# A flag read into VectorE's register ahead of the second eight, instead of at the branch that uses it

**Profiler page.** One profiled execution on the slowest core, in us unless ns is written; L12 is line 12 of the kernel. 1 busy time (PEld: TensorE's weight loads), 2 busy tenths in 40 slices (PEclk: granted clock), 3 DMA queues, 4 the chain that ended last, 5 costly groups with the idle time before them and its releaser, 6 DMA issues. The chain is left out here.

```text
span 3086.2 us, 48404 instructions
## 1 busy us (share of the span) xinstructions
PE 2954.9 (96%) x17512; PEld 2367.0 (77%) x17512; DVE 2240.9 (73%) x3277; ACT 1630.5 (53%) x2923; POOL 279.6 (9%) x673
## 2 busy tenths in 40 slices
PE   6999999999999999999999999999978899999899
PEld 5888888888878887777777888888756667777687
DVE  8888887766576758889879665535278999887553
ACT  5343422232364546777769534222288898888410
POOL 0000000000000001001100000000022442333100
PEclk8999999999999999999999999999979999999899
DMA  4434422257764523111127334332651111112774
GB/s 123 125 106 118 152 81 68 69 177 252 212 178 138 177 96 117 32 29 56 46 64 233 101 119 137 99 126 73 158 115 42 25 39 22 29 39 58 151 218 137
DMA packets 375234, 334.66 MB, mean 108 GB/s; under 512 B 97274, under 2 KB 328186, under 8 KB 368972
## 3 DMA queue, kind: packets, MB, share of 16 engines
q1 hardware_dynamic: 368676, 294.73, 33.4%
q0 software_dynamic: 5600, 36.51, 3.5%
q10 hardware_dynamic: 720, 0.31, 0.0%
HBM read 212.84 MB, written 108.68 MB: 104 GB/s over the span
## 5 line engine op out<-in xcount | busy, mean ns | idle before, releaser
L325 ACT ACTIVATE s_mx_w_hi<-s_mx_raw 128x512 fp32r<-128x512 f32 x224 | 138.5, 628 | 309.4 <-PE p_oa_acc L678 238.2
L678 PE MATMUL p_oa_acc<-s_h_a_hi,s_mx_w_hi 128*128 128x512 f32 x744 | 291.7, 392 | 10.7 <-DVE s_h_a_lo L420 9.4
L678 PE MATMUL p_oa_acc<-s_h_a_hi,s_mx_w_lo 128*128 128x512 f32 x744 | 290.6, 391 | 0.0
L678 PE MATMUL p_oa_acc<-s_h_a_lo,s_mx_w_hi 128*128 128x512 f32 x744 | 290.4, 390 | 0.0
L1794 DVE TENSOR_TENSOR_SCAN s_st_prod<-s_st_soft,s_st_prod 128x512 f32<-128x512 f32 x192 | 234.6, 1267 | 8.4 <-ACT s_st_soft L1721 7.6
L1721 ACT ACTIVATE s_st_soft<-p_st_z 128x512 f32<-128x512 f32 (+3 forms) x320 | 153.5, 533 | 109.2 <-PE p_st_z L1847 108.4
L3538 PE MATMUL p_sa_turn<-s_ident,s_sa_arg 128*128 128x128 f32 x1088 | 165.1, 287 | 44.2 <-ACT s_sa_prob L3136 23.5
L462 DVE TENSOR_TENSOR s_mx_w_lo<-s_mx_raw,s_mx_w_hi 128x512 fp32r<-128x512 f32 x224 | 153.0, 683 | 53.9 <-ACT s_mx_w_hi L325 52.5
L2627 PE MATMUL p_pr_ps<-s_h_hi,s_pr_w_hi 128*128 128x512 f32 (+1 forms) x680 | 183.1, 390 | 0.8 <-DVE s_pr_w_lo L2482 0.5
L2627 PE MATMUL p_pr_ps<-s_h_hi,s_pr_w_lo 128*128 128x512 f32 (+1 forms) x680 | 182.9, 389 | 0.0
L2627 PE MATMUL p_pr_ps<-s_h_lo,s_pr_w_hi 128*128 128x512 f32 (+1 forms) x680 | 182.8, 389 | 0.0
(11 more groups left out here) (457 smaller groups left out, 7349.7 us busy)
## 6 DMA issues: line engine op xcount, KB each, us to landing
s_mx_raw<-in_w_in_a SPq DMA_DIRECT2D x128, 256.0 KB, 3.8
s_pb_ada<-in_w_ada SPq DMA_DIRECT2D x16, 768.0 KB, 6.9
s_pr_raw<-in_w_in SPq DMA_DIRECT2D x21, 512.0 KB, 6.2
s_pr_work<-s_pr_stage SPq DMA_DIRECT2D x38, 256.0 KB, 4.4
d_rot_hi<-s_pr_rot POOLq DMA_DIRECT2D x9, 1024.0 KB, 4.3
d_rot_lo<-s_pr_stage POOLq DMA_DIRECT2D x9, 1024.0 KB, 6.3
d_y_t<-s_mx_y SPq DMA_DIRECT2D x16, 512.0 KB, 5.4
s_oa_y_raw<-d_y_t SPq DMA_DIRECT2D x16, 512.0 KB, 7.0
```

The lines of the kernel that those rows point to most:

```text
L678: ins = nc.tensor.matmul(bank, w[:, m, k, :], a[:, m, k, :], start=(k == 0 and n == 0), stop=(k == KH - 1 and n == 2))
```

**Timings so far.**

- time, median of 3 runs: 3087.33 us (3086.96 to 3091.48)
- the profiled execution's own time: 3087.96 us
- its span: 3086.2 us
- PE busy: 2954.9 us (96%)
- DVE busy: 2240.9 us (73%)
- ACT busy: 1630.5 us (53%)
- POOL busy: 279.6 us (9%)
- first to last bias written by the selection: 2288.4 to 2874.7 us

**Reference program.**

```python
def one_block(args):
    blk, qb, qib, wb = args
    q_pos = blk * Q_BLOCK + jnp.arange(Q_BLOCK)
    logits = jnp.einsum('bqhd,bsd->bqhs', qib.astype(jnp.float32), kf_idx) * (IDX_DIM ** -0.5)
    score = jnp.einsum('bqhs,bqh->bqs', jax.nn.relu(logits),
                       wb.astype(jnp.float32)) * (N_IDX_HEADS ** -0.5)
    causal = key_pos[None, :] <= q_pos[:, None]
    score = jnp.where(causal[None], score, -jnp.inf)
    _, sel = lax.top_k(score, k_top)
    ...
    s = jnp.where(valid[:, :, None, None, :], s, -jnp.inf)
    p = jax.nn.softmax(s, axis=-1)
    o = jnp.einsum('bqhgk,bqkhd->bqhgd', p, v_sel.astype(jnp.float32))
```

**Change tried.** The wait for `selected` and the load of `reported` into the register move out of `check_selection`, which VectorE reaches in the last quarter of the second pair, to the first quarter of that pair, just before the second MAX8. The branch stays where it was and uses the register's value.

```diff
-            def check_selection(qb):
-                i = place_of(qb)
-                dve.wait_ge(sorted_out, 6 * i + 6)
-                dve.wait_ge(selected, i + 1)
-                unfound = dve.value_load(reported[0:1, 0:1], min_val=0, max_val=2 * P)
+            def read_report(qb):
+                dve.wait_ge(selected, place_of(qb) + 1)
+                return dve.value_load(reported[0:1, 0:1], min_val=0, max_val=2 * P)
+
+            def check_selection(qb, unfound):
+                dve.wait_ge(sorted_out, 6 * place_of(qb) + 6)
                 with dve.If(unfound != 0):
...
                 if in_quarter(u, 1, 0) and now:
+                    unfound = read_report(now)
                     best_eight(now, 1)
                 if in_quarter(u, 1, 2) and now:
                     mark_eight(now, 1)
                 if in_quarter(u, 1, 3) and now:
                     dve.wait_ge(bits_in, 64)
-                    check_selection(now)
+                    check_selection(now, unfound)
                     set_bias(now)
```

**Predicted.** The prediction took VectorE and TensorE, both close to full in the selection stage, as the bound. 24 us of stops less 7.7 us removed gave 16 us net; half, 8 us, was added, for 3095.5 us, range 3088.5 to 3104.

**After the run.** About level: a run takes 0.31% more time than it did.

The changed kernel took 3098.43 us (median of 12 runs, 3092.74 to 3099.94) against 3087.14 us for the kernel before (12 runs, 3084.74 to 3093.69), 11.3 us more. The ratio is 1.0031, with a 95% interval of 1.0024 to 1.0039: slower. The profiled execution took 3095.09 us with a span of 3093.3 us.

The account below looks back on a forecast made before the run.

Parts of the forecast that it names:

- Direction and cause: Selection stage: VectorE waits at the second MAX8 for GpSimd's unwritten report; slower by over 0.2%, chance 0.6.
- The size of the stops: Ahead of the second MAX8: report waits plus visible register load, 24 us added, up to 5.1 us in a block.
- The gain: Ahead of the bias: VectorE's idle time removed, 7.7 us over all 14 blocks, none of it in the long blocks.
- The net: VectorE's time in the selection stage: 24 us added against 7.7 us removed, a net of 16 us.
- The share that reaches the end: Selection stage to kernel's end: half of the 16 us, 8 us, as VectorE's waits for products make up some.
- The other side: Stops ahead of the second MAX8 fall wholly into waits for products; 2 or 3 us return at the bias: 3085 us.

**Why the prediction was right.**

**The main cause, by number: VectorE now stops seven times, 17.8 us in all, ahead of the second MAX8 (the search for the second eight values), for a report that GpSimd has not written yet.** With that wait alone moved ahead of the second MAX8, and the register load left at the branch, the kernel took 3096.3 us, ratio 1.0029, as against 3098.4 us and 1.0031 with the whole change. With GpSimd's report written a few microseconds earlier, the changed kernel had no stop and took 3082.6 us, and the kernel before with the same early report took 3085.6 us.

**Direction and cause.** The forecast was slower, 3095.5 us in a range of 3088.5 to 3104, from VectorE waiting for the report in the blocks with few keys. Measured were 3098.43 us and the stops in just the blocks that were to have long ones. This step held.

**The size of the stops.** The forecast subtracted, block by block in the trace of before, the start of the second MAX8 from the time of the report, and added 1.0 us for the load. 24 us were forecast, 17.8 us measured. Two terms were too large. The load was put at the 1.0 us of idle time ahead of the bias; it is 0.64 us (0.91 us in the first block, at 640 keys). The rest of that idle time, 0.40 us, stays at the bias in the changed kernel, so it is not the load's; it lies between MATCH_REPLACE8, which marks the second eight, and the bias, where only the branch and waits are left. Over seven stops that is some 2.3 us too much, and the blocks where 0.2 us or 0.5 us was to show show none. And in four of the seven blocks in which VectorE stood still, the report came sooner than before: from the start of GpSimd's causal select of the next block's scores to the report's end it took 6.16 us at 896 keys before and 4.81 us after, 6.40 and 4.74 us at 1152, 4.95 and 4.61 us at 768, 4.69 and 4.44 us at 512, together 3.6 us. At 640, 1408 and 1280 keys it took the same within 0.02 us.

**The gain.** 7.7 us of idle time were to be removed ahead of the bias; 5.3 us were, for the same reason: 0.40 us in each of six blocks is no load. The forecast also had nothing standing there in the long blocks; in fact 0.57, 0.22 and 0.37 us stood there at 1408, 2048 and 1536 keys, and all of it went. The net was thus 12.5 us, not 16.

**The share that reaches the end.** This is the step that was mis-sized most. The forecast took half of the net, since VectorE has waits for products in which a late VectorE makes up time, and so came to 8 us. The waits hardly shrank: those ahead of the masks and the score sums were 106.6 us before and 104.4 us after. The stretch from the first MAX8 to the start of the last bias grew by 11.7 us against a net of 12.5, and with the wait alone by 11.8 us against 12.9 us of stops, so about nine tenths passed on. That net counts a microsecond saved at the bias like a microsecond of stop, which the runs do not bear out: with the early report, so without stops, 5.3 us less at the bias made the stretch 1.1 us shorter and the median 3.0 us, neither of them clear of the noise. Taken by themselves, the 17.8 us of stops cost 12.6 us of the stretch and 15.8 us of the median (the change with the late report against the change with the early one), seven to nine tenths. Either way it is well over the half that was forecast. Why the waits did not take the stops in is read from the traces and not shown by a run: TensorE and ScalarE wait for VectorE in turn, and where VectorE stops they can stop behind it. The waits of TensorE and ScalarE, 2200 to 2960 us, before:

```profile
ACT s_sa_arg L3119 <- DVE s_sa_low_top L3271: 45.6, 42, 5.2
...
PE p_sa_turn L3538 <- ACT s_sa_prob L3136: 23.5, 37, 2.1
...
PE p_sa_pr L3516 <- DVE s_sa_low_top L3271: 18.6, 12, 4.2
```

and after:

```profile
ACT s_sa_arg L3119 <- DVE s_sa_low_top L3271: 49.7, 47, 3.6
...
PE p_sa_turn L3540 <- ACT s_sa_prob L3136: 28.0, 37, 3.7
...
PE p_sa_pr L3518 <- DVE s_sa_low_top L3271: 21.5, 12, 4.6
```

Each row gives the waiter, what it waited for, us in total, times and the longest. ScalarE waited 4.1 us longer for masked scores, TensorE 2.9 us longer for a bank that a mask frees, and 4.5 us longer for ScalarE (another such wait of TensorE, for ScalarE's exponentials, fell by 3.1 us, 13.3 to 10.2). In all, TensorE was idle for 7.3 us more in the stretch. The waits have for the most part moved later with VectorE instead of taking its stops in. A net that was too large by 4 us and a share that was too small came together in a time 2.9 us below the measured one: the direction and the cause were foreseen, that the size came so close is in part luck.

**The other side.** That the stops would fall wholly into waits for products, for 3085 us, did not happen, by the same rows: the kernel took 3098.4 us.

**What to carry to other kernels.**

Before a wait is moved ahead, subtract, block by block, the time at which its flag is written from the time at which the waiting engine will now come to it: here one such table from the trace before told where all seven stops would be, and put them at 24 us where 17.8 were measured. A small load is not worth hoisting past its producer; either stop at the last place where the flag is already there, or first make the producer earlier, here by ranking ahead of the next block's search. In a pipeline where several engines wait for one another, idle time seen on the engine that is stopped need not be slack: here VectorE had 106.6 us of other waits in the stage, and still seven to nine tenths of its stops were paid.

**What the runs showed of the hardware.**

The register load costs about the same in either place where it can be seen: at 896 keys 0.60 us at the bias (idle time 1.00 to 0.40 us) and 0.64 us in a stop, at 640 keys, the first block, 0.88 us (1.29 to 0.41 us) and 0.91 us. At 384 keys, the last block, 0.87 us went at the bias. Why these two are dearer no run shows. It is not seen at all where VectorE still has earlier instructions to work off: in the kernel before, the bias of the block with 1664 keys has no idle time before it though wait, load and branch stand there. The Trainium skill, "DMA: Bandwidth & Descriptors", section "Latency and other measured facts", has a floor of about 600 ns for `tensor_load`; the figures at 896 keys agree with it, and those at 640 keys lie above it.

GpSimd got through its chain of small operations sooner in four of the seven blocks in which VectorE stood still, by 0.25 to 1.66 us, and in the other three not. GpSimd's three small additions at 896 keys, in the kernel before, beside what VectorE ran meanwhile:

```profile
2320.92 2.10 POOL L3068 TENSOR_TENSOR s_sa_found<-s_sa_found 128x4 f32<-128x4 f32 x3
...
2321.16 1.81 DVE L3252 SCALAR_TENSOR_TENSOR s_sa_score<-s_sa_relu,s_sa_w_idx,s_sa_score 128x1024 f32<-128x1024 f32 x2
```

and the same additions in the kernel after, in which VectorE stood still from 2320.34 to 2323.70:

```profile
2321.22 0.74 POOL L3068 TENSOR_TENSOR s_sa_found<-s_sa_found 128x4 f32<-128x4 f32 x3
```

2.10 us against 0.74 us; the long one ends at 2323.02, just after VectorE's score sums end at 2322.97. The three additions are one row, so it does not show which of them waited, and no run took this apart by itself. The Trainium skill, "SBUF — State Buffer", section "Who interferes with whom", says that a VectorE instruction with two inputs in SBUF contends with a GpSimd instruction that reads SBUF, and that the later one waits until the other is done. The score sum has two such inputs (`s_sa_relu` and `s_sa_score`), and these rows agree.
